# Gates of the second block: rounded x^T and its remainder side by side in one matmul

**Trace summary.** How to read it: one execution, slowest core, us unless ns; L and a number is a source line. 1 busy time by engine, 2 the same in 40 slices (tenths; PEclk the granted TensorE clock), 3 DMA queues, 4 the chain that set the end, 5 groups by cost and what they waited for, 6 DMA issues and landing times.

```text
span 1467.8 us, 21139 instructions
## 1 busy us (share of the span) xinstructions
PE 1431.0 (97%) x8624; PEld 1176.4 (80%) x8624; DVE 905.9 (62%) x1477; ACT 697.7 (48%) x1145; POOL 51.7 (4%) x116
## 2 busy tenths in 40 slices
PE   8999999999999999999999999999999999999985
PEld 7888899888888988889898888879899986445531
DVE  7566577666676765667768666577888685121122
ACT  7455555455554644545755555446546653112111
POOL 0000000000000000000022000000000040000000
PEclk9999999999999999999999999999999999999997
DMA  9754554564555555444345755544553479999995
GB/s 347 277 196 172 200 201 144 201 230 174 199 182 191 201 198 204 172 167 164 133 155 201 253 198 184 208 143 147 179 191 119 174 306 376 391 421 421 422 421 231
DMA packets 49623, 333.80 MB, mean 227 GB/s; under 512 B 5744, under 2 KB 6000, under 8 KB 11632
## 3 DMA queue, kind: packets, MB, share of 16 engines
q1 hardware_dynamic: 47792, 321.50, 58.4%
q10 hardware_dynamic: 1728, 10.88, 2.0%
HBM read 331.31 MB, written 1.05 MB: 226 GB/s over the span
## 4 chain that ended last, share of the span: by engine, by line
PE 88%; DVE 4%; DMA 2%; ACT 2%; POOL 2%; issue 1%; SPq 1%; DVEq 0%; POOLq 0%; ACTq 0%
PE psw L600 55%; PE psy L600 31%; PE psw L603 2%; DVE wlo L1907 1%; DMA raw<-in_we 1%; DMA hold<-in_we 1%; ACT whi L1353 0%; POOL r L2754 0%; SPq L2834 0%; DVE x L1992 0%; DVE xs L1916 0%; DVE x L2005 0%; ACT gb L1466 0%; DMA ar<-in_xT 0%; DVE r L1974 0%
## 5 line engine op out<-in xcount | busy, mean ns | idle before, releaser
L600 PE MATMUL psw<-xs,whi 128*128 128x512 f32 (+1 forms) x2384 | 651.8, 347 | 6.5 <-DVE wlo L1907 6.4
L1907 DVE TENSOR_TENSOR wlo<-raw,whi 128x1024 fp32r<-128x1024 f32 (+4 forms) x415 | 477.3, 1194 | 83.4 <-ACT whi L1353 78.7
L600 PE MATMUL psw<-xs,wlo 128*128 128x256 f32 x1848 | 489.1, 280 | 0.0
L600 PEld LDWEIGHTS psw<-xs,whi 128*128 128x128 f32 x2384 | 403.6, 189 | 54.0 <-DVE wlo L1907 6.4
L1353 ACT ACTIVATE whi<-raw 128x1024 fp32r<-128x1024 f32 (+4 forms) x415 | 402.2, 1024 | 9.4 <-PE psy L600 6.6
L600 PEld LDWEIGHTS psw<-xs,wlo 128*128 128x128 f32 x1848 | 350.0, 190 | 15.2
L1353 ACT ACTIVATE hf<-psw 128x256 f32<-128x256 f32 x82 | 31.1, 385 | 203.2 <-PE psw L600 203.2
L1945 DVE TENSOR_TENSOR hf<-hf,psw 128x256 f32<-128x256 f32 x82 | 34.1, 421 | 146.7 <-ACT hf L1353 146.7
L1353 ACT ACTIVATE ar<-psw 128x256 f32<-128x256 f32 (+3 forms) x125 | 55.0, 444 | 127.0 <-PE psw L600 114.5
L600 PE MATMUL psy<-whi,hhi 128*128 128x512 f32 x352 | 111.2, 390 | 0.0
L600 PE MATMUL psy<-whi,hlo 128*128 128x512 f32 x352 | 111.0, 389 | 0.0
(11 more groups left out here) (341 smaller groups left out, 1757.6 us busy)
## 6 DMA issues: line engine op xcount, KB each, us to landing
raw<-in_ws SPq DMA_DIRECT2D x189, 1024.0 KB, 4.8
hold<-in_we SPq DMA_DIRECT2D x46, 1024.0 KB, 12.5
raw<-in_we SPq DMA_DIRECT2D x24, 1024.0 KB, 13.0
ar<-in_we SPq DMA_DIRECT2D x21, 1024.0 KB, 13.3
gb<-in_ln ACTq DMA_DIRECT2D x8, 1024.0 KB, 5.5
raw<-in_ws SPq DMA_DIRECT2D x9, 768.0 KB, 4.2
raw<-in_ws SPq DMA_DIRECT2D x4, 672.0 KB, 3.9
raw<-in_ws SPq DMA_DIRECT2D x8, 256.0 KB, 6.2
```

The costliest lines, as they stand in the source:

```text
L600: return e.matmul(o, l, rr, start=start, stop=stop)
L1907: e.tensor_tensor(wlo[i % NS][:, c0:c1], raw_t[slot[i]][:, c0:c1], whi[i % NS][:, c0:c1].bitcast(f32), ALU.subtract).then_inc(*made.up((i, ...
```

**Starting point.**

| what | value |
|---|---|
| timed runs | 1468.54, 1469.21, 1470.13 us; median 1469.21 |
| profiled execution | span 1467.8 us, first to last instruction |
| median of the timed runs less the span | 1.4 us |
| PE busy | 1431.0 us, 97% |
| DVE busy | 905.9 us, 62% |
| ACT busy | 697.7 us, 48% |
| mean granted TensorE clock | 0.992 of full speed |
| DMA | 333.80 MB, mean 227 GB/s; about 420 GB/s in the expert stage |

**Reference program.**

```python
def mixer_sublayer(h, ...):
    proj = jnp.matmul(h, w_in)
    u_pool, u_conv, c_q, c_kv, k_r, g_logits = jnp.split(proj, IN_SPLITS, axis=-1)
    gates = jax.nn.sigmoid(g_logits.reshape(B, S, N_BRANCH, D) + b_gate)
    y_pool = jnp.matmul(pool_mixer(u_pool, pool_w, pool_scale), pool_proj)
    y_conv = jnp.matmul(conv_module(u_conv, ...), conv_proj)
    y_mla  = jnp.matmul(mla(c_q, c_kv, k_r, ...), mla_proj)
    merged = gates[:, :, 0] * y_pool + gates[:, :, 1] * y_conv + gates[:, :, 2] * y_mla
    return jnp.matmul(merged, w_out)
```

**Patch.** All 24 half tiles take the `parted` form. Its inner loop becomes a function `part`, which `parted` and TensorE's `gate_half` call: per k-block one matmul of 512 columns, whi against xhi and xlo side by side, and one of 256, wlo*xhi into the second half. ScalarE's `gate_half` now reads the second half with the bias, as a plain sum for all three gates. VectorE gets `gate_summed`, which adds the first half from the bank to ScalarE's result and gives the bank back; it stands one step later in VectorE's order, behind the rounding of a tile where there is one. The sigmoid of gate 0 becomes four calls of `gate_sigmoid` between ScalarE's two tile roundings under the pool projection; `gate_sigmoid` now waits for VectorE's sum.

```diff
@@ -654,19 +654,23 @@
                     ins = cols(b[0:m, 256 * j:256 * j + 256], w, m * j, m, hi, lo, wait)
                 ins.then_inc(*pe.up(("bank", key), w.used()))
 
+            def part(b, w, j, wait):
+
+                for k in range(w.kb):
+                    w.wait(k)
+                    wait(k)
+                    wh, wl = w.hi[:, k, 128 * j:128 * j + 128], w.lo[:, k, 128 * j:128 * j + 128]
+                    if k:
+                        mm(b[:, 256:512], wl, xhi[:, k, :], False, False)
+                    ins = mm(b[:, :], wh, xs[:, :, k, :], k == 0, k == w.kb - 1)
+                    if k == 0:
+                        mm(b[:, 256:512], wl, xhi[:, k, :], False, False)
+                return ins
+
             def parted(key, w, wait):
 
                 for j in range(2):
-                    b = bank(*key, j)
-                    for k in range(w.kb):
-                        w.wait(k)
-                        wait(k)
-                        wh, wl = w.hi[:, k, 128 * j:128 * j + 128], w.lo[:, k, 128 * j:128 * j + 128]
-                        if k:
-                            mm(b[:, 256:512], wl, xhi[:, k, :], False, False)
-                        ins = mm(b[:, :], wh, xs[:, :, k, :], k == 0, k == w.kb - 1)
-                        if k == 0:
-                            mm(b[:, 256:512], wl, xhi[:, k, :], False, False)
+                    ins = part(bank(*key, j), w, j, wait)
                     ins.then_inc(*pe.up(("bank", (*key, j)), *([w.used()] if j else [])))
 
             def parted_early(key, w, wait):
@@ -1031,8 +1035,7 @@
                 if f == 0:
                     gate["w"] = Tile("w_in_2", 2208 + 1024 * n + 256 * j)
                 w, b = gate["w"], bank("gate", n, j, f)
-                ins = cols(b[:, 0:256], w, 128 * f, 128, xhi, xlo, x_rows(6))
-                ins.then_inc(*pe.up(("bank", ("gate", n, j, f)), *([w.used()] if f else [])))
+                part(b, w, f, x_rows(6)).then_inc(*pe.up(("bank", ("gate", n, j, f)), *([w.used()] if f else [])))
 
             def project(name, hi, lo, wait, banks):
                 for j in range(2):
@@ -1699,12 +1702,12 @@
                     w.tile()
                 blk = 8 * n + 2 * j + f
                 need.wait_ge(*pe.at("bank", ("gate", n, j, f)))
-                e.activation(gate_t[n][j][:, 256 * f:256 * f + 256], place["gate", n, j, f][:, 0:256], ACT.Identity if n else ACT.Sigmoid,
-                             bias=P("b_gate", blk, blk + 1)).then_inc(*act.up(("gate", n, j), took(("gate", n, j, f))))
+                e.activation(gate_t[n][j][:, 256 * f:256 * f + 256], place["gate", n, j, f][:, 256:512], ACT.Identity,
+                             bias=P("b_gate", blk, blk + 1)).then_inc(*act.up(("gate", n, j, f)))
 
             def gate_sigmoid(n, j):
                 o = gate_t[n][j]
-                need.wait_ge(*act.at("gate", n, j))
+                need.wait_ge(*dve.at("gate", n, j, 1))
                 e.activation(o, o, ACT.Sigmoid).then_inc(*act.up(("gates", n, j)))
 
             for n in range(8):
@@ -1715,8 +1718,10 @@
                         for g in (2 * i, 2 * i + 1):
                             copy(mhi[:, g, :], place["poolw", i][:, 256 * (g % 2):256 * (g % 2) + 256],
                                  scale=P("pool_scale", g, g + 1)).then_inc(*act.up(("poolhi", i)))
-            for _ in range(2):
-                w.tile()
+            w.tile()
+            for j in range(4):
+                gate_sigmoid(0, j)
+            w.tile()
 
             def turn_qk(h):
                 if h > 1:
@@ -2334,9 +2339,18 @@
             e.tensor_tensor(x2, roped[:, 2, :, :, :], roped[:, 3, :, :, :], ALU.add).then_inc(*dve.up(("rope",)))
             gate = {"n": 0}
 
+            def gate_summed(m):
+                n, j, f = m // 8, m // 2 % 4, m % 2
+                o = gate_t[n][j][:, 256 * f:256 * f + 256]
+                need.wait_ge(*act.at("gate", n, j, f))
+                e.tensor_tensor(o, o, place["gate", n, j, f][:, 0:256], ALU.add).then_inc(
+                    *dve.up(("gate", n, j, f), took(("gate", n, j, f))))
+
             def gate_half():
                 if gate["n"] % 2 == 0:
                     w.tile()
+                if gate["n"]:
+                    gate_summed(gate["n"] - 1)
                 gate["n"] += 1
 
             for n in range(8):
@@ -2348,9 +2362,11 @@
                 conv_some(3)
             for i in range(2):
                 w.tile()
+                if i == 0:
+                    gate_summed(7)
                 for j in (2 * i, 2 * i + 1):
                     need.wait_ge(*pe.at("projected", "pool_proj_2", i))
-                    need.wait_ge(*act.at("gate", 0, j))
+                    need.wait_ge(*act.at("gates", 0, j))
                     e.tensor_tensor(G0[j], G0[j], place["y", "pool", j][:, :], ALU.mult).then_inc(*dve.up(("m0", j), took(("y", "pool", j))))
                     conv_some(2)
 
@@ -2365,10 +2381,15 @@
                 ins.then_inc(*dve.up(("mx_s", h)))
 
             for step in range(12):
+                if step:
+                    gate_summed(step + 7)
                 if 0 <= step - 1 < 8:
                     scores(step - 1)
                 conv_some(4 if 0 < step < 9 else 5)
-                gate_half()
+                if step % 2 == 0:
+                    w.tile()
+            gate_summed(19)
+            gate["n"] = 20
             need.wait_ge(*act.at("S", 7))
             then(e.reciprocal(ri_s, sm_s))
             need.wait_ge(*pe.at("values", 7))
@@ -2379,13 +2400,15 @@
                                 ALU.mult).then_inc(*dve.up(took(("heads", t))))
 
 
-            gate_half()
+            w.tile()
             conv_some(1000)
+            gate_summed(20)
             need.wait_ge(*pe.at("bank", ("mean",)))
             e.tensor_tensor(ca, ca, place["mean",][:, 0:256].unsqueeze(1).to_broadcast([128, 4, 256]),
                             ALU.subtract).then_inc(*dve.up(("centred",), took(("mean",))))
-            gate_half()
-            gate_half()
+            w.tile()
+            gate_summed(21)
+            gate_summed(22)
             for q in range(2):
                 rest(mlo[:, 2 * q:2 * q + 2, :], blocks(place["headsT", q][:, :], 256), mhi[:, 2 * q:2 * q + 2, :],
                      ("headshi", q)).then_inc(*dve.up(("headsT", q), took(("headsT", q))))
@@ -2395,7 +2418,7 @@
             for t in range(2):
                 ins = e.tensor_scalar(dg[:, 128 * t:128 * t + 128], ident, vc[:, 2 + t:3 + t], 512.0, ALU.mult, ALU.mult)
             ins.then_inc(*dve.up(("dg",)))
-            gate_half()
+            gate_summed(23)
             need.wait_ge(*pe.at("bank", ("rstd",)))
             need.wait_ge(*dve.at("centred"))
             e.tensor_tensor(ca, ca, place["rstd",][:, 0:256].unsqueeze(1).to_broadcast([128, 4, 256]),
```

**Predicted.** TensorE, 97% busy, was taken as the bound, with VectorE nearly full in the gates. Terms 3.0 - 1.6 + 0.8 + 1.6 + 0.4 = +4.2 us gave span 1472.0, plus 1.4 makes 1473.4 us; range 1470.0 to 1476.6.

**Outcome.** The edit hardly moved the run time (+0.26%).

The changed kernel takes 1473.27 us (median of 11 runs, 1472.22 to 1474.88), the kernel before 1469.55 us beside it (11 runs, 1468.54 to 1470.66). The ratio is 1.0026, with a 95% interval of 1.0018 to 1.0033: slower, by 3.7 us. The forecast was 1473.4 us. So the number is met, but in the two profiled executions two things that I hadn't in the sum make up about 1.5 us in one direction and 1.3 us in the other.

The account below looks back on a forecast made before the run.

Parts of the forecast that it names:

- Half tile 3: TensorE waits some 2.7 us for its bank, since VectorE's sum 1 stands behind a tile's rounding; 3.0 us late.
- Saving: Gate half tiles: one matmul less per k-block saves some 9 ns, 0.075 us a half tile; -1.6 us from half tile 3 on.
- Attention step 4: The turn of the second head's probabilities waits 0.8 us for the bank of half tile 10; bounds 0 and 1.2.
- the forecast path: Attention steps: sums 8, 9 and 10 end at 1114.2 on VectorE, TensorE wants half tile 10's bank at 1113.4.
- Variance: Late centred rows delay the next rounding and sum 21, whose bank the variance matmuls claim: 1.6 us, bounds 0.7 and 2.2.
- the 1 to 2 us that I named as a sign: Sign that the forecast is right: TensorE waits 1 to 2 us before the 128x1 variance matmuls.
- Sum 23: Behind the last half tile: the sum, ahead of VectorE's normalisation, pushes ScalarE's silu; +0.4 us, bounds 0 and 0.5.
- No room: The chain over ScalarE and VectorE from the silu to the output projection has no slack, so 0.4 us arrives there.
- Sigmoids: ScalarE's four sigmoids, 2.4 us, fit into 7.69 us idle under the pool projection and cost nothing; 2.4 us at most.
- rival 1: The clock falls in the pause at half tile 3: +5.7 to +7.2 us, 1474.9 to 1476.4 us; chance 0.25.
- My evidence against a fall: After 1.05 us of TensorE waiting at 1210.73 the granted clock was still 1.00, the upper level of 2.4 GHz.
- rival 2: The weight stream at the end takes the loss in: 0 to +0.6 us, 1469.2 to 1469.8 us; chance 0.1.

Follow-up runs that it names:

- e1: Kernel after, with VectorE's sum of half tile 1 ahead of the rounding of the next weight tile; 1473.26 us, ratio 1.0017 to the kernel before.
- e8: e4 with 7 of 8 k-blocks of each gate half tile in three matmuls of 256 columns again; ratio 0.9999 to the kernel before.
- e4: Kernel after, with sums 0, 1, 20, 21 early, sum 23 behind the normalisation, four conv taps moved to later attention steps; 1466.91 us, ratio 0.9982 to before.
- e9: Kernel after, with VectorE's sums of half tiles 1 and 21 each ahead of the weight tile rounding; 1470.24 us, ratio 1.0003 to the kernel before.
- e5: Kernel before, with only the first gate's sigmoids moved between ScalarE's two roundings under the pool projection; 1469.23 us, ratio 1.0000 to the kernel before.
- e7: Kernel before, with the variance matmuls also waiting for VectorE's remainders of the turned heads; 1475.47 us, ratio 1.0041 to the kernel before.
- e6: Kernel after, unchanged, run once more for a second trace; median 4.3 us over the kernel before, ratio 1.0028.

**Why the prediction was right.**

The terms were for the earlier trace rows; here is what each measured, by starts on TensorE counted from the first gate matmul.

- **Half tile 3, +3.0.** Measured +2.8 (2.89 late, less 0.12 of a later start). The cause was the order on VectorE, as the prediction has it: e1 took the wait away by that alone.
- **Saving, 0.075 us a half tile.** e8 against e4: 8.9 ns an instruction, 0.071 us a half tile, 1.7 us for 24. With it the 21 half tiles from 3 on save 1.5 us, where I had 1.6. The formula for a single matmul's gap in the Trainium skill, "TensorE: Matmul & The Clock Gate", section "Back-to-back issue gap", would make it, as an estimate, 2.5 ns an instruction; this measurement, like the earlier trace rows, disagrees, and decides.
- **Attention step 4, +0.8.** From half tile 8 to the mean lie 13 half tiles; e4 saves 0.95 us there, the kernel after 0.14. The difference is 0.8, as forecast, but only some 0.4 us of it came by the forecast path, the turn's claim of the bank of half tile 10; 0.25 us came ahead of it, through ScalarE's late copy, which the prediction doesn't have. So the size was met partly by luck. e9 shows 0.8 too, though its half tile 3 waits only 0.17 us, and e4 nothing. Of e4's five moves that of the taps alone lies in these steps, which points to VectorE's early taps; it wasn't run by itself.
- **Variance, +1.6.** Mis-sized: +1.05 (0.94 at its start, 0.11 more behind it); the wait itself, 0.79 us, stayed below the 1 to 2 us that I named as a sign. The path was right, but the centred rows came only 0.8 us later than TensorE's own delay (1156.48 against 1153.18, with the mean's matmuls 2.47 us late), where I had 1.4.
- **Sum 23, +0.4.** At the normalisation it is 0.42 (e9: 0.42 later behind the last half tile than before). At the output projection only 0.2 is left: from the end of half tile 23 to there it takes 23.65 us after, 23.64 in e9, and 23.46 before and in e4. "No room" was wrong for half of it.
- **Sigmoids, 0.** Right (e5).
- **The clock, rival 1.** I had the pause for the cause and the wrong place for it. I weighed the length of the wait alone, and so put the fall behind half tile 3, 2.7 us, where it never came. It came behind 0.79 us at the variance, and cost 1.5 us (2.96 to 4.42 us for half tile 23, with 0.07 of saving lost in it). The Trainium skill, "TensorE: Matmul & The Clock Gate", section "A second HAM failure mode: psum-queue depth-cycling", speaks of pauses again and again; this clock fell after one (e7). No run here has such a series in the gates.

My evidence against a fall was also read too near its wait. After the wait at the variance the clock stood at 1.00 for some 2 us more, and the row at 1211 to 1212 lies right behind its wait. A longer window of the kernel before shows that the clock held there all the same:

```profile
1208.00:1225.00 17.00, 15.94 (x95) 13.74 (x94) 10.45 (x33) 7.78 (x13) 2.24 (x3) 1.00 1.01 423
```

The terms as measured make 2.8 - 1.5 + 0.8 + 1.05 + 0.2 = +3.35 us; with the clock's 1.5 that is +4.85, and the stretch shows +4.9 and, in e6, +4.8. The forecast sum was 0.85 us too large (half tile 3, the variance and sum 23 by 0.95 together, less 0.1 of saving), and the clock, 1.5 us, wasn't in it; so at the output projection I was 0.7 us short of the trace (+4.2 against +4.9). **The end** then gave back 1.3 us: from the output projection's first matmul to the end of the span it is 280.1 us before (1467.8 less 1187.73) and 278.8 after. That isn't rival 2, by which the loads would have started when they did: they were 4.9 us late. It is the clock again, in the 16 matmuls of 3.65 and 1.96 us. In the twelve profiles this last part lay between 278.4 and 280.1, in no order with the change; without the 16 matmuls, which took from 1.96 to 3.65 us, it lies between 276.1 and 277.0, so they make about half of the spread. How often an execution meets the fall there the timed medians don't tell (+3.7 us here, +4.3 in e6). One step of the arithmetic was off as well: a run's time lies about 1.8 us above its own span in nearly all runs on record, where I had set one run's span against another's time and got 1.4.

So the forecast of +4.2 met a measured +3.7 with its paths right in the main and its sizes within 0.6 us each. That it was met so closely is luck: in the pair of profiles two effects of the clock that weren't in the sum (+1.5 and -1.7) nearly cancel.

**What to carry to other kernels.**

When a bank's release moves to another engine, what matters is the first instruction in that engine's order that stands between the data and the release, not that engine's load: here the same 24 additions cost 4.85 us of waits in one order (with the saving, +3.35) and nothing in another, with VectorE at 95 to 96% of the attention steps either way. A pause of TensorE is to be judged by its place as well as by its length: between transposes and one-column matmuls a wait of 0.8 us cost another 1.5 us of clock, and one of 2.4 us between matmuls of 256 and 512 columns cost none. And to tell an effect of 2 us in a run of 1470, compare a stretch of the trace from one fixed instruction to another, since the parts around it vary by as much.

**What the runs showed of the hardware that was not expected.**

- The price of the clock's fall varied by two with nothing in the wait to tell why: behind 0.79 us at the variance half tile 23 lost 1.5 us after and in e6 (4.42 us each time), and 2.3 us in e1 (1164.00 to 1169.27), where the variance's own matmuls were slowed too (2.19 against 1.81 us). In the two profiles with the longer fall (e1 and e7) the clock also fell sooner, 1.4 and 0.6 us behind the end of the wait, against 1.8 to 2.7 us in the other three; why isn't shown.
- The same instructions met the fall in some executions and not in others. From 716 to 720 us, far ahead of the change, it came in seven of the twelve profiles and not in the other five, the kernels before and after among these. The window in e1, and the same one before:

```profile
716.00:718.00 2.00, 2.00 (x12) 2.00 (x11) 2.00 (x4) 2.00 (x7) 0.00 (x0) 0.51 0.04 8
```
```profile
716.00:718.00 2.00, 2.00 (x19) 2.00 (x19) 2.00 (x3) 2.00 (x6) 0.00 (x0) 1.00 0.04 8
```

- In the last 50 us, where TensorE waits for the experts' weights again and again, the clock fell more than once in every profile, but not always in the same places or for as long. The last part of the span, which holds these falls, lay between 278.4 and 280.1 us, and the first gate matmul, which follows that at 716 us, between 1061.3 and 1063.5: as much as most effects of this change.
